# Per-head order instead of per-product order in two groups of small TensorE products

### What is the reference?

```python
def retention(q, k, v, g):
    ...
    scores = jnp.einsum('bnihd,bnjhd->bnhij', qc, kc) * intra_decay
    o = jnp.einsum('bnhij,bnjhv->bnihv', scores, vc)
    kv = jnp.einsum('bnjhd,hj,bnjhv->nbhdv', kc, key_decay, vc)
    ...
    o = o + jnp.einsum('bnihd,hi,nbhdv->bnihv', qc, query_decay, states)
    ...

def hgrn2(q, i, zf, g, lb, norm_g):
    ...
    def step(state, chunk):
        qn, kn, vn, lfn = chunk
        b = jnp.cumsum(lfn, axis=2)
        ...
        a = jnp.einsum('bhik,bhjk,bhijk->bhij', qn, kn, decay)
        o = jnp.einsum('bhij,bhjv->bhiv', a, vn) + jnp.einsum('bhik,bhkv->bhiv', qn * jnp.exp(b), state)
        ...
```

### What was edited?

In both places the loop over products inside which the heads ran becomes a loop over heads inside which the products run: a head's second product follows its first at once. In the retention stage there is one second product for each head, in the HGRN2 stage two (the two half blocks). The first product of every head now has `start=True`; before it was so for the first head of each bank alone.

```diff
@@ -1569,12 +1569,9 @@
                     for h in range(H):
                         rows, c = head(0, h)
                         val = RN[:, t, 2 * BW + h * HD:2 * BW + (h + 1) * HD]
-                        mm(PB[:, h % 2, c * HD:(c + 1) * HD], STM[:, h * P:(h + 1) * P], val, start=h < 2, stop=False,
-                           skip_group_check=True)
-                    for h in range(H):
-                        rows, c = head(0, h)
+                        mm(PB[:, h % 2, c * HD:(c + 1) * HD], STM[:, h * P:(h + 1) * P], val, start=True, stop=False)
                         mm(PB[:, h % 2, c * HD:(c + 1) * HD], QDT[rows, c * P:(c + 1) * P], rstate[rows, c, :],
-                           start=False, stop=True, skip_group_check=True)
+                           start=False, stop=True)
                     for h in range(H):
                         rows, c = head(0, h)
                         val = RN[:, t, 2 * BW + h * HD:2 * BW + (h + 1) * HD]
@@ -1635,11 +1632,9 @@
                     for h in range(H):
                         rows, p = head(0, h)
                         o = PD[:, h % 2, 2 * P + p * HD:2 * P + (p + 1) * HD]
-                        mm(o, AT[:, h * P:(h + 1) * P], val[:, h * HD:(h + 1) * HD], start=h < 2, stop=False,
+                        mm(o, AT[:, h * P:(h + 1) * P], val[:, h * HD:(h + 1) * HD], start=True, stop=False,
                            skip_group_check=True)
-                    for c in range(2):
-                        for h in range(H):
-                            rows, p = head(0, h)
+                        for c in range(2):
                             q = mm(PD[c * CH:(c + 1) * CH, h % 2, 2 * P + p * HD:2 * P + (p + 1) * HD],
                                    TQ2[rows, p * P + c * CH:p * P + (c + 1) * CH], hstate[rows, t % 2, c, p, :],
                                    start=False, stop=c == 1, skip_group_check=True)
```

### What did one profiled run look like?

How to read it: one execution, slowest core, us unless ns; L and a number is a source line. 1 busy time by engine, 2 the same in 40 slices (tenths; PEclk the granted TensorE clock), 3 DMA queues, 4 the chain that set the end, 5 groups by cost and what they waited for, 6 DMA issues and landing times.

```text
span 3522.1 us, 47212 instructions
## 1 busy us (share of the span) xinstructions
PE 2999.7 (85%) x15514; PEld 1638.3 (47%) x15515; DVE 1579.0 (45%) x2553; ACT 1173.1 (33%) x1823; POOL 245.7 (7%) x146
## 2 busy tenths in 40 slices
PE   6899896899998649999368998968999985699992
PEld 4456555444444425454134666554444443345441
DVE  3233464332333348656533334543332333478666
ACT  3223313222221047556221333032222210367652
POOL 0000000000001240000410000000000023300004
PEclk8989895799999779999678997958999997799995
DMA  9200102022112088777511001010122021689864
GB/s 365 97 1 1 48 1 60 1 60 60 30 54 72 24 322 340 281 273 298 191 58 60 1 1 48 18 43 25 36 60 52 31 72 70 234 337 369 311 229 161
DMA packets 197713, 422.18 MB, mean 120 GB/s; under 512 B 13700, under 2 KB 99888, under 8 KB 196752
## 3 DMA queue, kind: packets, MB, share of 16 engines
q1 hardware_dynamic: 174112, 328.65, 26.6%
q10 hardware_dynamic: 13552, 55.58, 4.0%
q0 software_dynamic: 9920, 36.29, 2.9%
HBM read 352.31 MB, written 72.35 MB: 121 GB/s over the span
## 4 chain that ended last, share of the span: by engine, by line
PE 64%; issue 11%; DVE 7%; PEld 4%; ACT 4%; DMA 3%; POOL 2%; DVEq 2%; POOLq 1%; SPq 1%; PEldq 1%; ACTq 0%
PE PA L1729 14%; PE PB L1748 7%; PE PA L1394 6%; PE PA L1395 6%; PE PA L1396 6%; PE PB L1395 3%; PE PB L1396 3%; PE PB L1394 3%; PE PC L1375 2%; PE PB L1488 1%; PE PB L1597 1%; PE PD L1515 1%; PEld PA L1394 1%; POOLq L509 1%; POOL RC L510 1%
## 5 line engine op out<-in xcount | busy, mean ns | idle before, releaser
L1729 PE MATMUL PA<-XT,RA 128*128 128x512 f16 x2304 | 511.4, 382 | 36.8 <-DVE RA L879 33.1
L1729 PEld LDWEIGHTS PA<-XT,RA 128*128 128x128 f16 x2304 | 226.8, 99 | 303.6 <-issue 42.3
L879 DVE SCALAR_TENSOR_TENSOR XT<-OT,XT 128x1024 f16<-128x1024 f32 x256 | 300.1, 1243 | 105.8 <-ACT XT L770 105.8
L770 ACT ACTIVATE XT<-OT 128x1024 f16<-128x1024 f32 x256 | 247.4, 1043 | 150.2 <-DMA OT<-in_w_e_in_dram 108.1
L1394 PE MATMUL PA<-XT,W 128*128 128x512 f16 x704 | 269.2, 382 | 14.0 <-ACT WK L733 5.9
L1395 PE MATMUL PA<-XT,W 128*128 128x512 f16 x704 | 268.9, 382 | 0.0
L1396 PE MATMUL PA<-XT,W 128*128 128x512 f16 x704 | 268.8, 382 | 0.0
L1748 PE MATMUL PB<-W,WK 128*128 128x512 f16 x1152 | 260.1, 383 | 8.6 <-DVE W L879 5.7
L879 DVE SCALAR_TENSOR_TENSOR W<-W 128x512 f16<-128x512 f32 (+2 forms) x288 | 177.4, 658 | 170.6 <-ACT W L582 158.6
L1394 PE MATMUL PA<-W,XT 128*128 128x512 f16 (+1 forms) x640 | 233.4, 365 | 13.2 <-DVE W L879 12.3
L1395 PE MATMUL PA<-W,XT 128*128 128x512 f16 (+1 forms) x640 | 232.8, 364 | 0.0
(11 more groups left out here) (320 smaller groups left out, 4628.5 us busy)
## 6 DMA issues: line engine op xcount, KB each, us to landing
OT<-in_w_e_in_dram SPq DMA_DIRECT2D x256, 512.0 KB, 7.6
RA<-in_w_e_out_dram SPq DMA_DIRECT2D x128, 512.0 KB, 6.3
W<-in_w_in_dram SPq DMA_DIRECT2D x104, 512.0 KB, 6.1
RA<-rows SPq DMA_DIRECT2D x50, 512.0 KB, 5.3
rows<-WK ACTq DMA_DIRECT2D x48, 512.0 KB, 5.7
rows<-RA ACTq DMA_DIRECT2D x1, 16384.0 KB, 58.6
BR<-in_w_branch_dram SPq DMA_DIRECT2D x16, 512.0 KB, 6.9
W<-in_w_out_dram SPq DMA_DIRECT2D x16, 512.0 KB, 5.1
```

The lines of the kernel that those rows point to most:

```text
L770: nc.scalar.activation(EIS[:, 0, k, :], WEI[:, k, :], ACT.Copy, scale=SW).then_inc(ei_hi, 1)
L879: return stt(dst, src, scale, high, ALU.mult, ALU.subtract)
L1729: q = mm(PA[:, half, :], ROWS[:, a, k * P:(k + 1) * P], EIS[:, b, k, half * HALF:(half + 1) * HALF], start=k == 0 and a + b == 0, stop=k = ...
```

### What were the times without the change?

| | |
|---|---|
| time, median of 3 runs | 3523.81 us (3522.61 to 3526.88) |
| profiled execution | 3523.81 us, span 3522.1 us |
| TensorE busy (products / weight loads) | 2999.7 us, 85% / 1638.3 us, 47% |
| VectorE, ScalarE, GpSimd busy | 45%, 33%, 7% |
| granted TensorE clock, mean | 0.89 |
| chain that ended last | 64% products on TensorE, 11% issue, 7% VectorE |
| HGRN2 blocks of layer 2, start of line 1626 in three successive ones | 2319.05, 2330.08, 2342.16 us |

### Faster or slower?

Change in run time: +1.4%.

The changed kernel takes 3570.89 us against 3523.21 us, a ratio of 1.0136 (95% interval 1.0121 to 1.0150): 48 us slower. The profiled execution spans 3573.8 us, 51.7 us more than the one before.

What follows compares the result with a forecast made beforehand. TensorE was taken to bound retention, and a chain through TensorE, ScalarE and VectorE the HGRN2 loop. Retention's 5.4 us plus HGRN2's 5 us made 10.4 us more, so 3534 us, within 3523 to 3546 us.

Steps and rivals of the forecast that it cites:

- The direction: Whole kernel: slower, at 3534 us; chances faster 0.1, same 0.28, slower 0.62.
- the path: All 5.4 us in retention counts; HGRN2's delay passes through TensorE, ScalarE and VectorE in 8 of 16 blocks.
- the sum: Retention's 5.4 us plus HGRN2's 5 us, 10.4 us more; products and weight loads as many as before.
- A second product that stands alone: Retention: eight second records priced at 116 ns, not 74 ns; 0.34 us a block, 5.4 us in 16 blocks.
- All of the retention stage's loss: Retention: TensorE is the bound, so all 5.4 us in the 16 blocks of two layers lengthens the kernel.
- The clock in retention: Retention: priced from one whole 13.70 us block at a granted clock of 1.00, with no term for a lower clock.
- the second products were to double nearly: HGRN2: sixteen 64x64 records, 0.72 us at half clock, take 0.6 us more; counted in 8 blocks, 5 us.
- The strongest way to a faster end: HGRN2: overlap kept, eight blocks raised to full clock save 8.4 us, 3515 us; chance of faster 0.1.

### Why was the prediction wrong in size?

The direction, both stages and the path were right; the size was not: 10 us more was forecast, 48 us was measured. The missed step is the price of the new order on TensorE, in both stages: the sum held nothing for the changes between weights of different shape. That is shown by runs in the retention stage (30.4 us more, by starts in the timelines) and argued in the HGRN2 stage (19.4 us more). A lower granted clock came on top.

- **Main cause.** In the retention stage the order per head alternates products with weights of 128 rows and of 64 rows, and each such change costs about 0.14 us at full clock: the next weights are not loaded beside the product ahead, as they are in a run of one shape. In the changed kernel the sixteen records of a block take 2.81 us, a head's two records of one product 0.36 us. With the second products made 128 rows high, in the same order and to the same places, the sixteen take 1.82 us and two of them 0.22 us, and the block goes from 15.0 to 14.03 us; the seven changes account for the 0.99 us. With three changes instead of seven the block was 14.01 us; the kernel before, with one, has 13.73 us. The Trainium skill states the rule: TensorEngine Tiling (Array Packing), section Tiling Modes, Key Properties, says that changing the tiling mode, not just the tile, drains TensorE. The traces agree: a load that follows the other shape starts with its own product, one that follows the same shape up to 0.21 us ahead of it.
- **A second product that stands alone was priced as a full-height one, 0.34 us a block more.** The overlap of row halves is lost, and its size was not far off: the run with full-height second products was 0.30 us a block above the kernel before. As that kernel itself pays one change, the overlap comes to some 0.44 us (an estimate, 0.30 + 0.14). But the sum held nothing for the change of shape itself, which the kernel before pays only once in these sixteen records: six more are 0.84 us. The measured term is 1.27 us a block, 20 us in 16 blocks, not 5.4 us.
- **All of the retention stage's loss was put on the path.** Right. With the retention part alone changed, the kernel took 28.6 us more; the 16 longer blocks and five blocks of 16.7 us, at a granted clock of 0.90, make up 29 us.
- **The clock in retention was taken to stay at the full level.** It did not: in the changed kernel six of the 16 blocks, at 0.90, took 1.6 to 1.7 us more each, some 10 of the 48 us. TensorE shows as busy throughout these blocks too, so the busy share gave no sign. In the runs with seven changes a block, four to six blocks of the 16 lost the clock so; with the shape kept at 128 rows, or with heads in pairs, none did. Why just these blocks is not settled.
- **In HGRN2 the second products were to double nearly, 0.6 us more at half clock, and that was to count in 8 of 16 blocks.** Right in the path, wrong in both numbers. The products of a block went from 2.45 to 4.02 us at half clock, 1.57 us more: both the 128x128 records and the 64x64 ones now follow the other shape at every head, seven changes in place of one. From the second head on, the first product takes 0.61 us in place of 0.43 us, for which the sum held nothing, and a head's second ones take 0.41 us in place of 0.18 us. ScalarE then waits for them in 16 of 16 blocks, 39.2 us in all, where it had waited in 8, 8.3 us in all. At half clock a block went from 12.08 to 13.61 us. That the change of shape is the cause here as well is argued and not shown: the records look as in retention (at full clock two 128x128 records take 0.37 us there too), but no run kept one shape in HGRN2, and the lost overlap was not told apart.
- **The strongest way to a faster end was to be more HGRN2 blocks at full clock.** The opposite was measured: layer 2's HGRN2 stage went from a granted 0.60 to 0.50. With the HGRN2 part alone changed, the kernel took 15.0 us more, with one block of each layer still at 0.65 and 11.3 us long. The whole change kept such a block in layer 1 alone; why is not settled.
- **Rivals that fell.** With each second product adding to another head's columns than the first product ahead of it, the retention block was 15.0 us all the same (3553.6 us against 3554.3 us with the retention part alone changed), so it isn't a wait for sums just written. With the old start flags the whole change took 3572.8 us, so it isn't the flags.

### What carries over to other kernels?

Order small products by the shape of their weights (rows and columns of the array that they take), not by the result that they belong to: keep all of one shape in a run. Here that is shown for float32 products with weights of 128x128 and 64x128. Price an order by its changes of shape as well as by its records: a mean read within a run (here 116 and 74 ns) does not carry over to records that alternate, two of which took 0.36 us. Ask as well what the longer order does to the clock: here six retention blocks and most HGRN2 blocks ran at half clock for a part or all of their time.

### What did the hardware show that was not expected?

A change between weights of 128x128 and 64x128 float32 costs about 0.14 us at full clock ((2.81 - 1.82) / 7, with a record of 64 rows that stands alone taken to cost as much as one of 128), more than a whole record of the run of 128x128 (0.116 us). Four heads in two pairs, with two changes more than before, took 0.28 us more, which is the same price. A second product made twice as high, over all 128 rows, was the cheaper one in this order: 1.82 us for the sixteen records against 2.81 us (that run also summed the other head's part, so it measures the price and does not replace the kernel).
